# Four of fourteen shifted tiles projected inside the decode attention of a two-layer hybrid decoder step

### What is the reference?

```python
h = rms_norm(x, W['mix_norm'][l])
proj = h @ W['w_in'][l]
xin, gb, gc, z, q, k, v, gates = jnp.split(proj, [o1, o2, o3, o4, o5, o6, o7], axis=-1)
...
z_prev = jnp.concatenate([shift_state[:, None].astype(z.dtype), z[:, :-1]], axis=1)
zm = z + (z_prev - z) * mu
...
k_past = cache_k[l, page_table].reshape(Bd, past_len, 2 * H_C, DH_C)
v_past = cache_v[l, page_table].reshape(Bd, past_len, H_C, 2 * DH_C)
k_all = jnp.concatenate([k_past.astype(k_new.dtype), k_new], axis=1)
v_all = jnp.concatenate([v_past.astype(v_new.dtype), v_new], axis=1)
return diff_attn_block(q, k_all, v_all, q_pos, k_pos, lam, subln_w, lam_init)
```

### Which lines change?

Tiles 10 to 13 of the shifted projection are computed in `sample_attention`, as 8 half tiles of four chunks. After each group of turned keys of sequences 1 to 7, TensorE takes one step of three matmuls; the last 8 of the 64 steps stand between the last turn of weights and the last product with the values. ScalarE and VectorE split one half tile of weights (128x512) for each sequence, VectorE scales one finished tile out of PSUM for every two sequences, and the DMA queue loads the weights, stores each finished tile to DRAM and brings all four back at the start of the next stage. To free the second dense PSUM buffer, some small results move to other banks, and two small products move in TensorE's order. `project_shifted` then makes 10 tiles instead of 14, and mixes the four early ones with their shifted copies before its own loop.

```diff
+Z_EARLY = 4
+Z_LEFT = CZ - Z_EARLY
...
     def sample_attention(self, l, proj, y, vtok, tile):
+        z_raw = [norm(f"z_raw{i}", [P, 4, P]) for i in range(2)]
+        z_hi, z_lo = ([norm(f"z_{n}{i}", [P, 4, P], F32R) for i in range(2)] for n in ("hi", "lo"))
+        stage = [tile(f"z_stage{i}", [P, NT]) for i in range(2)]
+        halves = 2 * Z_EARLY
...
+        def z_split(act, k):
+            act.wait_ge(self.f_loaded[k % 2], 16 * (k // 2) + 16)
+            if k >= 2:
+                act.wait_ge(self.f_done, k - 1)
+            act.activation(z_hi[k % 2][:], z_raw[k % 2][:], ACT.Copy).then_inc(self.f_hi, 1)
...
+        def z_products(pe):
+            for k in range(halves):
+                u, hf = divmod(k, 2)
+                pe.wait_ge(self.f_lo, k + 1)
+                if u and hf == 0:
+                    pe.wait_ge(self.f_out, u)
+                for c in range(4):
+                    w_hi, w_lo, h = z_hi[k % 2][:, c, :], z_lo[k % 2][:, c, :], 4 * hf + c
+                    for half in range(2):
+                        t, o = slice(half * NH, (half + 1) * NH), self.D[1][:, half, 0:NH]
+                        pe.matmul(o, w_hi, self.h_hi[:, h, t], start=(h == 0), stop=False)
+                        pe.matmul(o, w_hi, self.h_lo[:, h, t], start=False, stop=False)
+                        mm = pe.matmul(o, w_lo, self.h_hi[:, h, t], start=False, stop=(h == KD - 1))
+                        if c == 3 and half == 1:
+                            mm.then_inc(self.f_done, 1)
+                        yield
...
                     page_loads(page[b], cv, values(b), vload[b % 2])
+                    if b + 1 < halves:
+                        z_load(b + 1)
...
+                    if b >= 2 and b % 2 == 0:
+                        z_store(b // 2 - 1)
...
                         Q.did(tr, f"kturn{b}_{n}")
+                        if b:
+                            next(z_part)
...
                     if b + 1 < NB:
                         turn_keys(b + 1)
+                    if b:
+                        back(b - 1)
...
                     Q.did(mm, f"turn{b}")
-                    if b:
-                        back(b - 1)
                     if b + 1 < NB:
                         scores(b + 1)
+                    else:
+                        for _ in range(2 * 4):
+                            next(z_part)
                     pe.wait_ge(vload[b % 2], 16 * NPG * (b // 2 + 1))
                     A.wait(pe, f"turned{b}")
+                    if b + 1 < NB:
+                        new_scores(b + 1)
...
                         keys(b + 1)
+                        z_split(act, b + 1)
...
                         keys(b + 1, (4, 6))
+                        z_rest(dve, b + 1)
+                        if b % 2:
+                            z_out(b // 2)
...
     def project_shifted(self, l, z, last, tile):
-        pairs, mu0 = CZ // 2, VEC["tm_mu"][0]
+        pairs, mu0 = Z_LEFT // 2, VEC["tm_mu"][0]
...
+                sp.dma_start(z[:, Z_LEFT:CZ, :], self.z_d).then_inc(self.loads[1], 16)
...
+                def shift_early(i):
+                    c, d = Z_LEFT + i, diff[i % 2]
+                    zc = z[:, c, :]
...
+                    V.did(dve.tensor_tensor(d[:, 1:TP], zc[:, 0:TP - 1], zc[:, 1:TP], ALU.subtract))
...
+                    V.did(dve.scalar_tensor_tensor(zc, d[:], self.vec[:, c + mu0:c + mu0 + 1], zc, ALU.mult, ALU.add), f"early{i}")
+                dve.wait_ge(self.loads[1], 16)
                 A.wait(dve, "state")
+                for i in range(Z_EARLY):
+                    shift_early(i)
+                V.own(dve)
                 self.chase(dve, lambda k, s: self.split_lo(dve, k, s), [(pairs, 1, shift, None)])
```

More of the change, by code:

```diff
@@ L1160, in __init__ @@
         self.gates_d = nc.dram_tensor("gates_scratch", (P, 3 * KD, NT), F32).ap()
+        self.z_d = nc.dram_tensor("z_scratch", (P, Z_EARLY, NT), F32).ap()
         self.x_d = nc.dram_tensor("x_scratch", (P, KD, NT), F32).ap()
@@ L1905, in sample_attention @@
         sq_s, rstd_s = norm("sq_s", [P, HC, NS]), norm("rstd_s", [P, HC, NS])
+        z_raw = [norm(f"z_raw{i}", [P, 4, P]) for i in range(2)]
+        z_hi, z_lo = ([norm(f"z_{n}{i}", [P, 4, P], F32R) for i in range(2)] for n in ("hi", "lo"))
+        assert norm.at[0] <= self.x_at + 4 * KD * NT
+        stage = [tile(f"z_stage{i}", [P, NT]) for i in range(2)]
+        halves = 2 * Z_EARLY
+        assert halves == NB
+        new_at, back_at = 448, 256
+        assert (NPG + 1) * HC * TS <= new_at
         sw = VEC["subln_w"][0]
@@ L1916, in sample_attention, with z_rest @@
         who = lambda n: (V, A)[n % 2]
+        def z_split(act, k):
[3 more added lines that the diff above has]
+            act.activation(z_hi[k % 2][:], z_raw[k % 2][:], ACT.Copy).then_inc(self.f_hi, 1)
+        def z_rest(dve, k):
+            dve.wait_ge(self.f_hi, k + 1)
+            dve.tensor_tensor(z_lo[k % 2][:], z_raw[k % 2][:], z_hi[k % 2][:].bitcast(F32), ALU.subtract).then_inc(self.f_lo, 1)
+        def z_products(pe):
[14 more added lines that the diff above has]
+                        yield
         with nc.Block() as block:
@@ L1920, in _, with z_load, z_store @@
             def _(sp):
+                win = io["w_in"].rearrange("l (c p) n -> p (l c) n", p=P)
+                def z_load(k):
+                    u, hf = divmod(k, 2)
+                    if k >= 2:
+                        sp.wait_ge(self.f_lo, k - 1)
+                    sp.dma_start(z_raw[k % 2][:], win[:, ds(l * KD + 4 * hf, 4), (COL_Z + Z_LEFT + u) * P:(COL_Z + Z_LEFT + u + 1) * P])\
+                      .then_inc(self.f_loaded[k % 2], 16)
+                def z_store(u):
+                    sp.wait_ge(self.f_out, u + 1)
+                    sp.dma_start(self.z_d[:, u, :], stage[u % 2][:]).then_inc(self.f_stored[u % 2], 16)
+                z_load(0)
                 ck = io["cache_k"].rearrange("l g t m d -> t (l g) (m d)")
@@ L1939, in _ @@
                         page_loads(page[b + 2], ck, kp[b % 2], kload[b % 2])
+                    if b >= 2 and b % 2 == 0:
+                        z_store(b // 2 - 1)
                 Q.wait(sp, f"pv{NB - 2}")
-                win = io["w_in"].rearrange("l (c p) n -> p (l c) n", p=P)
                 for s in range(2):
@@ L1944, in _ @@
                       .then_inc(self.w_loaded[s], 16)
+                z_store(Z_EARLY - 1)
+                for i in range(2):
+                    sp.wait_ge(self.f_stored[i], 16 * (Z_EARLY // 2))
             @block.gpsimd
@@ L1962, in _ @@
             def _(pe):
+                z_part = z_products(pe)
                 def turn_keys(b):
@@ L1986, in scores, with new_scores @@
                                       start=True, stop=True)
+                def new_scores(b):
                     for c in range(CB):
-                        mm = pe.matmul(self.D[1][strip(c), 0, 0:NS], qs[:, c, :], proj[:, 16 + c, TP:NT],
+                        mm = pe.matmul(self.E[0][strip(c), 1, new_at:new_at + NS], qs[:, c, :], proj[:, 16 + c, TP:NT],
                                        start=True, stop=True)
@@ L1995, in back @@
                         A.wait(pe, f"out{b - 1}")
-                    Q.did(pe.transpose(self.D[1][:, 1, 0:P], rows[:], self.ident[:]), f"back{b}")
+                    Q.did(pe.transpose(self.E[1][:, 1, back_at:back_at + P], rows[:], self.ident[:]), f"back{b}")
                 turn_keys(0)
                 scores(0)
+                new_scores(0)
                 for b in range(NB):
@@ L2006, in _ @@
                         A.wait(pe, f"sq{h}")
-                        Q.did(pe.matmul(self.D[1][:, 0, :], self.ones[:], sq[:], start=True, stop=True), f"sum{h}")
+                        Q.did(pe.matmul(self.D[0][:, 0, :], self.ones[:], sq[:], start=True, stop=True), f"sum{h}")
                     for j in range(NPG + 1):
@@ L2028, in _ @@
                 A.wait(pe, "sq_s")
-                Q.did(pe.matmul(self.D[1][:, 0, 0:HC * NS], self.ones[:], sq_s[:].rearrange("p h t -> p (h t)"),
+                Q.did(pe.matmul(self.D[0][:, 0, 0:HC * NS], self.ones[:], sq_s[:].rearrange("p h t -> p (h t)"),
                                 start=True, stop=True), "sum_s")
@@ L2050, in out @@
                     A.own(act)
-                    own = self.D[1][:, 1, 0:HC * (n_at + TS)].rearrange("p (h x) -> p h x", h=HC)[:, :, 0:TS]
+                    own = self.E[1][:, 1, back_at:back_at + HC * (n_at + TS)].rearrange("p (h x) -> p h x", h=HC)[:, :, 0:TS]
                     A.did(act.activation(y[:, 8:12, TP + b * TS:TP + (b + 1) * TS], own, ACT.Copy), f"out{b}")
                 keys(0)
+                z_split(act, 0)
                 for b in range(NB):
@@ L2063, in _ @@
                             act.activation(self.whi[s][:], self.raw[s][:], ACT.Copy).then_inc(self.w_hi, 1)
+                    if b:
+                        out(b - 1)
                     h = head_at(b)
@@ L2069, in _ @@
```

(36 more changed lines are left out.)

### Where does the old version spend its time?

One profiled execution on the slowest core, in us unless ns is written; L12 is line 12 of the kernel. 1 busy time (PEld: TensorE's weight loads), 2 busy tenths in 40 slices (PEclk: granted clock), 3 DMA queues, 4 the chain that ended last, 5 costly groups with the idle time before them and its releaser, 6 DMA issues. The chain is left out here.

```text
span 3573.1 us, 78814 instructions
## 1 busy us (share of the span) xinstructions
PE 3370.0 (94%) x31594; PEld 3179.5 (89%) x31594; DVE 2387.0 (67%) x4004; ACT 1496.2 (42%) x2772; POOL 524.2 (15%) x672
## 2 busy tenths in 40 slices
PE   6999999889899989999999999998898998999998
PEld 5999998768888789999999999987697887999998
DVE  6949686644555557949787686865455555688593
ACT  5525443342233334525554454433413333455353
POOL 2101203300122201101110011051002221021010
PEclk9999999998999999999999999999999999999999
DMA  2323333384111152323323233334821111523232
GB/s 82 96 87 93 97 106 114 113 278 128 55 38 41 31 187 77 95 83 95 88 84 92 87 95 110 95 112 154 284 77 46 38 50 49 179 81 93 85 91 84
DMA packets 530513, 354.81 MB, mean 99 GB/s; under 512 B 38242, under 2 KB 479500, under 8 KB 529394
## 3 DMA queue, kind: packets, MB, share of 16 engines
q1 hardware_dynamic: 505088, 334.02, 30.6%
q10 hardware_dynamic: 25074, 15.91, 1.6%
HBM read 321.34 MB, written 28.51 MB: 98 GB/s over the span
## 5 line engine op out<-in xcount | busy, mean ns | idle before, releaser
L246 DVE TENSOR_TENSOR slot_lo<-block,slot_hi 128x512 fp32r<-128x512 f32 (+1 forms) x540 | 370.1, 686 | 281.6 <-ACT slot_hi L235 280.3
L235 ACT ACTIVATE slot_hi<-block 128x512 fp32r<-128x512 f32 (+1 forms) x540 | 333.3, 618 | 436.9 <-PE dense L595 257.5
L593 PE MATMUL dense<-ffn_a_hi,slot_hi 128*128 128x288 f32 x1408 | 416.8, 296 | 0.0
L594 PE MATMUL dense<-ffn_a_lo,slot_hi 128*128 128x288 f32 x1408 | 415.4, 295 | 0.0
L595 PE MATMUL dense<-ffn_a_hi,slot_lo 128*128 128x288 f32 x1408 | 414.0, 294 | 0.0
L235 ACT ACTIVATE slot_hi<-sum 128x512 fp32r<-128x512 f32 x318 | 201.1, 632 | 284.7 <-PE dense L377 151.9
L595 PEld LDWEIGHTS dense<-ffn_a_hi,slot_lo 128*128 128x128 f32 x1408 | 265.2, 188 | 0.0
L594 PEld LDWEIGHTS dense<-ffn_a_lo,slot_hi 128*128 128x128 f32 x1408 | 264.3, 188 | 0.0
L375 PE MATMUL extra<-h_hi,slot_hi 128*128 128x288 f32 x848 | 251.4, 296 | 13.2 <-DVE ffn10t_gate L481 3.2
L593 PEld LDWEIGHTS dense<-ffn_a_hi,slot_hi 128*128 128x128 f32 x1408 | 263.7, 187 | 0.0
L1262 PE MATMUL dense<-h_hi,whi 128*128 128x288 f32 x768 | 259.2, 337 | 3.2 <-DVE attn_vtok L1638 2.9
(11 more groups left out here) (476 smaller groups left out, 9492.1 us busy)
## 6 DMA issues: line engine op xcount, KB each, us to landing
block<-in_ffn_w_gate_dram SPq DMA_DIRECT2D x176, 256.0 KB, 3.3
raw<-in_w_in_dram SPq DMA_DIRECT2D x76, 512.0 KB, 4.0
page<-in_cache_v_dram SPq DMA_DIRECT2D x128, 256.0 KB, 5.5
block<-in_ffn_w_down_dram SPq DMA_DIRECT2D x96, 256.0 KB, 2.9
page<-in_cache_k_dram SPq DMA_DIRECT2D x96, 256.0 KB
block<-in_ffn_w_up_dram SPq DMA_DIRECT2D x88, 256.0 KB, 3.0
block<-in_w_in_dram SPq DMA_DIRECT2D x72, 256.0 KB, 3.1
block22a<-in_ffn_w_up_dram SPq DMA_DIRECT2D x48, 256.0 KB, 3.2
```

The lines of the kernel that those rows point to most:

```text
L235: self.A.did(act.activation(out, tile, ACT.Copy), f"hi{key}")
L246: self.V.did(dve.tensor_tensor(lo, tile, hi.bitcast(F32), ALU.subtract), f"lo{key}")
L593: pe.matmul(o, w_hi[:, c - lo, :], self.a_hi[:, c, t], start=(c == 0), stop=False)
L594: pe.matmul(o, w_hi[:, c - lo, :], self.a_lo[:, c, t], start=False, stop=False)
```

### What were the times without the change?

| what | value |
|---|---|
| time, median of 3 (lowest to highest) | 3576.18 us (3576.13 to 3578.04) |
| profiled execution: its own time, its span | 3575.21 us, 3573.1 us |
| TensorE matmul busy, share of the span | 3370.0 us, 94% |
| VectorE busy, share | 2387.0 us, 67% |
| ScalarE busy, share | 1496.2 us, 42% |
| granted TensorE clock, mean (1 is full) | 0.984 |
| 767 to 795 us (decode attention, layer 0): TensorE busy, DMA share | 24.38 of 28.00 us, 0.90 |
| 824 to 838 us (its end): granted clock | 0.50 |
| 850 to 900 us (shifted tiles, layer 0): TensorE busy, granted clock | 50.00 of 50.00 us, 1.00 |

### What was expected?

TensorE was taken to bound the stage of the shifted tiles. Per layer -25.6 + 12 (attention) + 4 (last steps) + 5 (stall) = about -4.5 us, -9 us for both: 3567 us, range 3546 to 3586.

### What happened to the run time?

Change in run time: -0.72%.

The changed kernel takes 3552.14 us (median of 4, 3550.84 to 3554.43) against 3577.05 us for the kernel before in the same comparison: ratio 0.9928, 95% interval 0.9915 to 0.994, about 25 us or 0.7% faster. The profiled execution took 3551.45 us, with a span of 3549.7 us.

A forecast was written before the change was run, and what follows sets the result against it.

The forecast's parts named there:

- the last eight steps: Tail of decode attention: 3.2 us at full clock, nearly double at the low clock there, some hidden: 4 us per layer.
- What left the stage of the shifted tiles: TensorE-bound stage of the shifted tiles: four tiles fewer remove 25.6 us in each layer, 51 us in all.
- what attention grows by: Decode attention: eight steps, 3.2 us, against 2.0 us of eviction waits; 2 us per sequence, 14 us over seven, 12 net.
- the waits for keys: Decode attention: later arrival of the sequences covers waits for keys, some 2 us off the 14 us.
- each change from transposes to the dense product: Steps among the keys in decode attention: 0.23 us instead of 0.13, about 0.1 us more for each step.
- The stall in the next stage: Start of the shifted tiles' stage: VectorE mixes early tiles first, TensorE stalls about 4.5 us, perhaps with lower clock after.
- The mix itself: VectorE at the start of the next stage: four early tiles at 2.25 us each, 9 us.
- The way to the other side: Attention: loads and stores delay pages, steps cost 0.6 us, stall lowers clock; 22 us growth per layer, 3585 us; slower 0.25.

### Why was the prediction right in direction and too small in size?

The prediction was 9 us faster, 3567 us, within 3546 to 3586 us; 25 us were measured, 3552.14 us. The 9 us were what was left of 51 us of removed work after terms of nearly the same size, and faster had a chance of only 0.48: the direction came out of a mechanism that was right, with terms that were not sure enough to vouch for it. The traces put the change's two stages at 27.6 us. Of the 18 us or so that the forecast lacked, nearly 12 us are the steps among the keys, and most of the rest the last eight steps.

- **Main cause.** Steps of three dense matmuls between the groups of turned (transposed) keys fill time in which TensorE waited for VectorE and ScalarE to empty the PSUM buffers (the evictions). In layer 0's attention its idle time fell from 23.3 to 13.8 us. 192 matmuls of 0.133 us, 25.6 us, left the stage of the shifted tiles in each layer; decode attention grew by only 7.3 and 6.7 us. With the same steps put behind the eight groups instead of between them, attention grew by 19.7 and 21.3 us over the kernel before, and the time was 3581.41 us: the whole gain gone. With the new order of the small products but no early tiles it was 3577.76 us: no gain from the order by itself.
- **What left the stage of the shifted tiles: right.** Forecast 25.6 us a layer less a stall of 4.5 to 5 us; measured -22.2 us in layer 0, which is about 25.6 less the 3.55 us that TensorE waited, and -19.4 us in layer 1, where a lower clock behind the stall took some 2.6 us more.
- **The step that failed: what attention grows by.** The prediction added 2 us for each of the seven sequences with steps, 12 us per layer after the waits for keys. Measured, these sequences grew by 0.3 to 1.8 us in layer 0, 0.92 us on average, 6.5 us in all, and by 5.8 us in all in layer 1. (The other 0.8 us of layer 0 are 1.0 us ahead of the first step, whose cause stays open, less 0.2 us in the tail.) The error lay in the reading of one row: 1.09 us for eight transposes was taken as their cost, 4.4 us for 32. That row includes the modelled end of the last one, 0.27 us. The pitch is (1.09 - 0.27) / 7 = 0.117 us, 3.7 us for 32; and the phase lasted 6.2 us to the next row's start, where the prediction had 6.4 us to the modelled end of its last row. So there were 2.5 us to fill, not 2.0. With a step between them, four transposes and three matmuls, switches included, follow at 0.84 us where nothing waits (729.64 to 730.48 us of the changed kernel), 6.7 us for eight, where the prediction reckoned with 4.4 + 3.2 + 0.8 = 8.4 us. Measured were 7.44 us: eight steps lengthened the undisturbed phase by 1.24 us. The 0.1 us for each change from transposes to the dense product was right (0.09 us).
- **The second term that was too large: the last eight steps.** Forecast 4 us a layer at the low clock, some of it hidden. Measured: from the last-but-one product with the values to the next stage 17.96 us became 17.75 us in layer 0, and 16.98 became 17.8 us in layer 1. In layer 0 the steps took 4.7 us (831.79 to 836.5 us), the first three of them while the weights were still being evicted, until 834.17 us. What paid for the others is the clock: it was back at 1.00 from 835 to 841 us, where before it was 0.50 throughout the tail, from 824 to 838 us, so the last product with the values took 1.96 us for 3.64 us. The 18 matmuls that turn the last weights ran at full clock too, 2.32 us for 3.97 us; with the new order alone, behind the same idle time of 1.96 us, they took 3.98 us, so it is not the order that sped them up. With six of the eight steps left out, the product with the values took 3.64 us and the tail was only 0.6 us shorter. Where the clock was low for longer, though, the tail with the same eight steps took up to 19.4 us (early tiles mixed later, layer 0; steps behind the groups, both layers). So the steps cost between nothing and 2.3 us a layer, by the clock.
- **The stall in the next stage: right.** Forecast 4.5 us, with perhaps a lower clock after, as VectorE first mixes the four early tiles with their shifted copies; measured 3.55 and 3.57 us, and in layer 1 a clock of 0.53 from 2610 to 2617 us. With the four mixes spread over four tiles the stall went, the stage took 67 us in both layers, and the time was 3544.46 us. The mix itself was 1.86 us a tile for the forecast 2.25 us.
- **The way to the other side**, loads and stores that push back the pages of keys in the DMA queue: it did not come. TensorE's waits for pages in attention fell from 3.6 to 2.6 us in layer 0 and from 2.4 us to none in layer 1, about the 2 us that the prediction took off for them, as each sequence came later.

### What carries over to other kernels?

Where an engine works in a ping-pong with the engines that empty its buffers, independent work belongs between the groups, in small pieces (0.40 us here, against waits of 0.15 to 0.67 us; no run varied the size): the same pieces behind the groups are paid in full. Read the room from the start-to-start pitch of rows, not from durations, which run to the modelled end of the last instruction. When work moves into an earlier stage, look at what its leftovers do at the start of the next: spreading them one to a tile was worth another 7.7 us.

### What did the runs show of the hardware?

Dense matmuls behind the idle time of the tail brought the clock back before the stage's last product with the values: it took 1.95 to 1.96 us in both layers of all three kernels with the eight steps, and 3.64 us in both layers with two steps and a wait of 0.48 to 0.49 us behind them. So 24 more matmuls in layer 0's tail of the changed kernel did not lengthen it. The clock also came back while only transposes ran. In the kernel before, TensorE sat idle for 2.64 us until 755.04 us and then ran only transposes:

```profile
755.20:758.70 3.50, 3.50 (x17) 2.80 (x16) 1.38 (x2) 0.60 (x1) 0.00 (x0) 0.51 1.04 397
758.70:761.20 2.50, 2.37 (x17) 1.66 (x17) 1.50 (x4) 1.20 (x2) 0.00 (x0) 1.00 0.38 73
```

The clock was 0.51 in the first 3.5 us of them and 1.00 behind that. The Trainium skill, "TensorE: Matmul & The Clock Gate", Part 4 (PE-mode transpose), has the full clock not engage for transposes; these rows differ from it, for float32 transposes. The same section of the Trainium skill gives about 275 ns for one in a kernel; the median row here, which runs to a modelled end, is 273 ns, which agrees, but rows of that length followed each other every 117 ns.

Passing from transposes to the dense product cost some 0.09 us a step: in the changed kernel the first matmul of a step is followed by the second after 0.22 us (771.09 and 771.31 us), where the third follows after 0.13 us.
